# Decoder layer (retention, pooling, hierarchical experts): front half reordered, and the second LayerNorm's scale and shift on GpSimd

## The chip, the cores and the metric

One Trainium2 chip, all 8 NeuronCores; each core computes one sequence of the batch (2048 tokens of width 1024), and no core exchanges data with another. The metric is the device time of the slowest core in microseconds, one launch. Which core is slowest depends on its tokens: they are routed to experts, and the number of occupied overflow slots differs.

## What is computed

Cut from the reference; `ada` is six rows of 1024 per sequence, computed from the conditioning vector:

```python
ada = (silu(c) @ w_ada + b_ada)[:, None, :]
shift1, scale1, gate1, shift2, scale2, gate2 = jnp.split(ada, 6, axis=-1)
u = _layer_norm(x) * (1.0 + scale1) + shift1
q, k, v, g, p = jnp.split(u @ w_in, 5, axis=-1)          # five blocks of 512 columns
qr, kr = _rotary(q, cos, sin), _rotary(k, cos, sin) * 128 ** -0.5
r = _retention(qr, kr, v)                                # 4 heads of 128, chunks of 128, a state carried along
ret_out = silu(g) * (per-head LayerNorm of r) * ret_gn_w
pooled = _multi_scale_pool(p)                            # trailing means over 2, 4, 8, 16 tokens, less p
pool_out = einsum(pooled, w_pool) * pool_scale
mix = concat([ret_out, pool_out]) @ w_out
x = _layer_norm(ALPHA * x + gate1 * mix, ln1_w, ln1_b)
u2 = _layer_norm(x) * (1.0 + scale2) + shift2
y = _hier_moe(u2, ...)                                   # best of 4 groups, best 2 of its 8 gated-MLP experts
out = _layer_norm(ALPHA * x + gate2 * y, ln2_w, ln2_b)
```

## The kernel before

Each engine has a program of its own, written out by hand (`pe_prog`, `dve_prog`, `act_prog`, `pool_prog`, `sp_prog`), and runs it in order; the order is the program's, and semaphores join the engines. Tokens are worked in 16 tiles of 128 and, for the projections, in 4 blocks of 4 tiles.

**Head.** GpSimd's queue loads four of the twelve 512-column chunks of w_ada (1 MB each in SBUF, as bf16) and the five blocks of w_in (P, K, Q, V, G in this order, 1 MB each). SyncE's queue loads constants, the positions broadcast to 128 partitions (1 MB) and then x, a tile of 0.5 MB at a time, into two buffers, tile t after tile t-2 has been normalised (`v_xn`). Behind x3 come the pooling matrices `amat0`, `amat` and the mask (1 MB together, semaphore `d_amat`). ScalarE sums each tile and its squares (L644, L646), VectorE makes the statistics (L835 to L840), GpSimd takes the power -0.5 of one column (`root`, L1258), VectorE normalises to bf16 (L850). Then VectorE computes the rotary angles of blocks 0 and 1 (`ang`, L807 to L825, 17 operations on 128x512 each), and after that adds the bias to the w_ada chunks (L857 to L861), of which TensorE computes one at a time (L344, 32 matmuls) in PSUM bank 4. TensorE transposes the four tiles (L355) and ScalarE copies them with scale and shift to `uTb` (L656).

**Blocks.** For tile t of block b TensorE projects P (L366), K and Q of one head for the whole block (L376), and V and G of tile s = t-4 (L366), so retention runs one block behind. Bands (L392, L394) are the pooling means; `pool_block` (L402) multiplies by w_pool after the fourth tile, in four matmuls each of which waits for ScalarE's copy of the one ahead (L724). `perm` (L383) is the half rotation, VectorE multiplies by cosine and sine (L869, L871), GpSimd adds the two (L1263). Scores, state, and the norm of each head's output (L875 to L913) are VectorE's. At the end of a block come the next block's transposes and copies. The angles of blocks 2 and 3 are computed at tiles 1 and 3, a chunk of w_ada at every odd tile.

**Tail.** The last four retention chunks run alone, then four rows of `ada` are spread over all partitions (L513, L519 on TensorE, L743 on ScalarE) for gate1, scale2, shift2 and gate2, and w_out is multiplied by them (L971, L973).

**LayerNorm stage**, tile by tile: `out_proj` (L531, 16 matmuls), `h_sum` (L981: residual, with the row sum), squares on ScalarE (L749), `x1_in` and `x1_out` (L988, L993: first LayerNorm, two passes over 1024 columns), squares again (L754), `u2_in` and `u2_out` (L1003: add the mean, times the scale row; L1008: times the root, plus the shift row), store of u2 to DRAM as bf16 (L1319, GpSimd's queue), transposes in float32 (L540), copy (L760), router logits (L548, L1012). TensorE's order is transposes of t, out_proj of t+2, logits of t. At t = 1, 8 and 13 GpSimd's queue also starts loads of expert weights (L1309, 1.5 MB each, three of them at t = 1).

**Experts and end.** The router (L1037 on) makes slots of 256 tokens, 32 experts and up to 15 overflow slots; per slot a gather, two matmul stages, a scatter to `ytok` (L1352, L593, L607, L620, L1187, L1367). Then `ytok` is added to `acc` by DMA (L1373) and the final LayerNorm runs (L1211 to L1225), its output stored by SyncE's queue.

## Time and profile before

| | us |
|---|---|
| median of 3 runs (lowest to highest) | 1292.18 (1289.22 to 1309.66) |
| the profiled execution | 1292.09 |
| its span, core 1, the slowest | 1290.5 |
| spans of the eight cores | 1219.6 to 1290.5 |
| busy: TensorE, its weight loads, VectorE | 761.9, 518.3, 603.1 |
| busy: ScalarE, GpSimd | 302.6, 408.5 |

All rows are of core 1; PE is TensorE's matmuls, PEld its weight loads, DVE VectorE, ACT ScalarE, POOL GpSimd, SP SyncE. In a view by stages each line has a stretch in us from the span's start, its length, then the busy us (and the number of instructions) of PE, PEld, DVE, ACT and POOL, the granted TensorE clock as a share of 2.4 GHz, the mean busy share of the 16 DMA engines, and GB/s. In a timeline a line has the start, the us, the engine, the line of the kernel, the operation, output<-input by the program's names, the count, and in brackets the idle time ahead of it and what ended it. In the chain of waits a line is a piece of the path that ended last: start, us, what ran.

### The profile page before, as it was taken

Reading aid. Unit: us, or ns where it says so; the run is one execution under the profiler, and the core shown is the slowest. Engines: PE = TensorE matmul, PEld = TensorE weight load, DVE = VectorE, ACT = ScalarE, POOL = GpSimd, SP = SyncE. Lnnn points to the kernel's source line nnn. Section 1 sums busy time; section 2 is a strip of 40 time slices with the busy share of each in tenths; the row PEclk is TensorE's granted clock in tenths of the full one; section 3 lists DMA queues with packets and bytes.
Section 4 is the critical chain, followed back from the end, with each engine's and each line's share of the span. In section 5 each row is a group of like instructions: output and inputs, shape, how many; then the busy total and the mean of one; then the engine's idle time right before and its main releaser. Section 6 shows DMA issues by size and latency. Waiting matters only on the chain.

```text
span 1290.5 us, 16376 instructions; the slowest of 8 cores (1219.6 to 1290.5 us)
## 1 busy us (share of the span) xinstructions
PE 761.9 (59%) x5260; PEld 518.3 (40%) x5260; DVE 603.1 (47%) x1145; ACT 302.6 (23%) x462; POOL 408.5 (32%) x428
## 2 busy tenths in 40 slices
PE   0006679797983666566543496756778677884000
PEld 0003445454542443344332374544556455663000
DVE  0043667474656344554546342332334343443667
...
GB/s 165 182 171 13 98 50 83 35 75 33 1 112 20 33 111 142 65 107 49 83 66 0 66 112 199 186 179 200 170 187 197 206 194 210 162 75 109 250 292 175
DMA packets 46769, 156.99 MB, mean 122 GB/s; under 512 B 19290, under 2 KB 20058, under 8 KB 39392
## 3 DMA queue, kind: packets, MB, share of 16 engines
...
q14 instruction: 35, 0.29, 0.1%
...
## 4 chain that ended last, share of the span: by engine, by line
DMA 32%; PE 31%; DVE 16%; issue 11%; ACT 5%; POOL 2%; another core or an unknown queue 2%; DVEq 1%; SPq 0%; POOLq 0%; ACTq 0%
DMA ytok<-M 16%; PE pp L366 5%; PE pp L531 5%; DMA M<-u2d,M 5%; DMA M<-x 5%; PE pp L607 4%; PE pp L376 4%; DMA M<-ytok 4%; PE pp L540 2%; DMA u2d<-M 2%; DVE M L1187 2%; DVE M L1008 1%; PE pp L620 1%; ACT M L656 1%
## 5 line engine op out<-in xcount | busy, mean ns | idle before, releaser
L607 PE MATMUL pp<-M 128*128 128x256 bf16 x1504 | 204.9, 301 | 8.1 <-issue 6.8
L607 PEld LDWEIGHTS pp<-M 128*128 128x128 bf16 x1504 | 161.6, 109 | 43.2 <-issue 12.0
L1187 DVE SCALAR_TENSOR_TENSOR M<-pp,M,G 128x1024 f32<-128x1024 f32 x94 | 116.7, 1279 | 118.3 <-DMA ytok<-M 107.9
L1258 POOL TENSOR_TENSOR RC<-RC 128x1 f32<-128x1 f32 x64 | 67.6, 1056 | 298.6 <-DVE RC L837 298.3
L1367 POOL DMA_INDIRECT ytok<-M x94 | 95.1, 1012 | 207.8 <-DVE M L1187 188.4
L593 PE MATMUL pp<-RC,M 128*128 128x128 bf16 x752 | 67.2, 256 | 104.5 <-DMA M<-u2d,M 96.8
L776 ACT ACTIVATE M<-pp 128x1024 bf16<-128x1024 bf16 x47 | 48.1, 1024 | 284.5 <-PE pp L593 239.2
L593 PEld LDWEIGHTS pp<-RC,M 128*128 128x128 bf16 x752 | 57.8, 116 | 122.3 <-issue 117.8
L366 PE MATMUL pp<-M 128*128 128x512 bf16 x384 | 99.4, 408 | 12.7 <-ACT M L656 12.7
L1352 POOL DMA_INDIRECT M<-u2d,M x94 | 96.4, 1026 | 31.8 <-issue 24.0
L1202 DVE TENSOR_TENSOR M<-pp,M 128x512 bf16<-128x512 f32 x47 | 32.4, 690 | 148.0 <-PE pp L607 61.0
L1263 POOL TENSOR_TENSOR M<-M 128x512 bf16<-128x512 f32 x32 | 40.6, 1269 | 184.8 <-DVE M L871 184.4
L620 PE MATMUL pp<-M 128*128 128x512 bf16 x376 | 90.1, 379 | 5.0 <-issue 4.1
L531 PE MATMUL pp<-M 128*128 128x512 bf16 x256 | 83.7, 500 | 0.0
L540 PE MATMUL pp<-RC,M 128*128 128x128 f32 x128 | 31.0, 424 | 82.9 <-DVE M L1008 82.9
L344 PE MATMUL pp<-RC,M 128*128 128x1 bf16 x384 | 11.5, 164 | 103.1 <-DVE RC L861 85.2
L376 PE MATMUL pp<-M 128*128 128x512 bf16 x256 | 61.5, 383 | 0.0
L366 PEld LDWEIGHTS pp<-M 128*128 128x128 bf16 x384 | 38.2, 103 | 57.4 <-issue 23.8
L540 PEld LDWEIGHTS pp<-RC,M 128*128 128x128 f32 x128 | 25.1, 224 | 84.7 <-issue 84.7
L787 ACT ACTIVATE M<-pp 128x512 f32<-128x512 f32 x47 | 28.1, 597 | 119.3 <-PE pp L607 81.3
L344 PEld LDWEIGHTS pp<-RC,M 128*128 128x128 bf16 x384 | 11.2, 98 | 105.1 <-issue 103.5
L620 PEld LDWEIGHTS pp<-M 128*128 128x128 bf16 x376 | 36.4, 98 | 41.8 <-issue 8.8
...
## 6 DMA issues: line engine op xcount, KB each, us to landing
...
M<-w_in POOLq DMA_DIRECT2D x5, 1024.0 KB, 55.0
...
```

The source lines that it names most:

```text
L366: q = pe.matmul(pb(bk), lhsT=u[:, kc, ts], rhs=wsl[blk][:, kc, :], start=(kc == 0), stop=(kc == 7))
L376: q = pe.matmul(pb(bk), lhsT=wsl[which][:, kc, hsl[h]], rhs=u[:, kc, :], start=(kc == 0), stop=(kc == 7))
L531: q = pe.matmul(pb(2 * mp + hh), lhsT=cat[t][:, kc, :], rhs=wout[:, kc, hh * 512:(hh + 1) * 512], start=(kc == 0), stop=(kc == 7))
L540: q = pe.transpose(out=pb(2 + kc // 4)[:, (kc % 4) * 128:(kc % 4 + 1) * 128], in_=xn2[t % 2][:, kc * 128:(kc + 1) * 128], identity=ident)
L593: q = pe.transpose(out=pbb(a)[:, (k % 4) * 256 + tt * 128:(k % 4) * 256 + (tt + 1) * 128], in_=ug[sl[tt]][:, k * 128:(k + 1) * 128], ident ...
L607: q = pe.matmul(pb(2 + a)[:, fc * 256:(fc + 1) * 256], lhsT=ws[sl][:, k, fc * 128:(fc + 1) * 128], rhs=uTg[s % 2][:, k, :], start=(k == 0) ...
L620: q = pe.matmul(pb(4 + 2 * tt + hh), lhsT=hT[s % 2][:, fc, tt * 128:(tt + 1) * 128], rhs=w2s[sl][:, fc, hh * 512:(hh + 1) * 512], start=(f ...
L776: act.activation(out=uTg[s % 2][:, 0:4, :], in_=pbb(0).rearrange("p (k t) -> p k t", k=4), func=AF.Copy).then_inc(a_uTg, 1)
L1187: dve.scalar_tensor_tensor(out=yst[n % 4], in0=pp(2 + tt), scalar=gslot[:, col:col + 1], in1=gate_b, op0=ALU.mult, op1=ALU.mult).then_inc( ...
L1258: pool.tensor_tensor(out=stat[:, c0 + 3:c0 + 4], in0=stat[:, c0 + 3:c0 + 4], in1=negh[:, 0:1], op=ALU.pow).then_inc(g_rs, 1)
L1352: pool.indirect_dma_start(out=ug[b_], out_offset=None, in_=u2d, in_offset=bass.IndirectOffsetOnAxis(ap=gidx[:, col:col + 1], axis=0), boun ...
L1367: pool.indirect_dma_start(out=ytok, out_offset=bass.IndirectOffsetOnAxis(ap=sidx[:, col:col + 1], axis=0), in_=yst[n % 4], in_offset=None, ...
```

## The change

In the head x0 is loaded ahead of the constants and x1 to x3 into buffers of their own; the positions come in three parts; the angles of block 0 are computed first, those of block 1 after tile 0, those of blocks 2 and 3 by GpSimd in eight quarters at tiles 2 to 9. The next block's transposes and copies are spread over tile 3 of a block (`nxt_x`), `pool_out` works tile by tile, w_pool's scale moves into w_out, the w_ada chunks 4 to 11 are computed at tiles 3 to 7, gate1's row and the scaling of w_out in block 3. The last four retention chunks run in the first four passes of the LayerNorm stage, with the other gate rows; the second LayerNorm of a tile runs a pass (in passes 4 to 6 two tiles at once) behind its first. There VectorE only adds the mean and multiplies by the root (`u2_norm`); GpSimd multiplies by the scale row and adds the shift row. out_proj runs one tile ahead, ahead of the transposes. The last stage waits for `acc` in fours. Semaphores of the LayerNorm statistics are split by kind.

```diff
-        ada = [B((CAT + i * 2048) if i < 4 else (WO + (i - 4) * 2048), 2048, BF16, "p (k n) -> p k n", k=8) for i in range(6)]
+        ada = [B(CAT + i * 2048, 2048, BF16, "p (k n) -> p k n", k=8) for i in range(4)]
...
-        xin = [B(S0 + 4096 + i * 1024, 1024) for i in range(2)]
+        xin = [B(S0 + 4096 + i * 1024, 1024) for i in range(2)] + [B(S0 + 9472 + i * 1024, 1024) for i in range(2)]
...
-        pos_all = B(S0 + 16128, 2048, I32)
...
+        pos01 = B(S0 + 16128, 1024, I32)
+        pos23 = B(WO, 1024, I32)
+        t_dve = (B(S0 + 14080, 512, I32), B(S0 + 14592, 512), B(S0 + 15104, 512), B(S0 + 15616, 512))
+        t_pool = (B(WO + 1024, 512, I32), B(WO + 1536, 512), B(WO + 2048, 512), B(WO + 2560, 512))
+
+
+        ahome = (0, 1, 2, 3, 4, 5, 10, 11, 14, 15, 6, 7, 8, 9, 12, 13)
+        acc = [B(X + ahome[t] * 1024, 1024) for t in range(NT)]
...
+        ada_at = {3: [4], 4: [5], 5: [6, 7], 6: [8, 9], 7: [10, 11]}
+        x_count = lambda t: 16 if t < 4 else 16 * (t // 2)
+        x_slot = lambda t: t if t < 4 else t % 2
+        out_pair = lambda t: 1 if t <= 4 or t % 2 == 0 else 0
+
+
+        second = [[], [], [], [], [0, 1], [2, 3], [4, 5]] + [[m - 1] for m in range(7, 17)]
...
+                    nxt_x = i == 3 and b < 3
                     if t == 0:
                         pe.wait_ge(d_win[0], 16)
                     tok_proj(t, PB, (a_ptok, t + 1)).then_inc(mm_p, 1)
                     if b:
                         scores(s)
+                    if nxt_x and b:
+                        tok_proj(s, VB, (a_v, s + 1)).then_inc(mm_v, 1)
+                        tok_proj(s, GB, (a_sg, s + 1)).then_inc(mm_g, 1)
+                    if nxt_x:
+                        xT(b + 1, 0)
                     if t == 0:
                         pe.wait_ge(d_win[1], 16)
                     kq_proj(b, KB, i)
+                    if nxt_x:
+                        xT(b + 1, 1)
                     if t == 0:
-                        pe.wait_ge(d_amat, 48)
+                        pe.wait_ge(d_amat, 64)
                     band(t)
+                    if nxt_x:
+                        xT(b + 1, 2)
...
+                    pool_out(t)
...
+                    for j in ada_at.get(t, ()):
+                        ada_chunk(j)
+                    if t == 11:
+                        pe.wait_ge(v_ada, 12)
+                        gate_T(0, 4)
+                    if t == 12:
+                        gate_rows(0, (4, 3))
...
+            ring_banks = [0, 1]
             pe.wait_ge(v_wo, 8)
             pe.wait_ge(a_cathi, 16)
             out_proj(0)
-            out_proj(1)
-            pe.wait_ge(d_rc, 48)
-            for t in range(NT):
-                u2_T(t)
-                if t + 2 < NT:
-                    out_proj(t + 2)
-                logits(t)
+            for m in range(17):
+                if m < 4:
+                    s = 12 + m
+                    scores(s)
+                    tok_proj(s, VB, (a_v, s + 1)).then_inc(mm_v, 1)
+                    tok_proj(s, GB, (a_sg, s + 1)).then_inc(mm_g, 1)
+                    kv(s)
+                    ret_out(s)
+                if m + 1 < NT:
+                    out_proj(m + 1)
+                if m < 4:
+                    roT(12 + m - 1)
+                    if m:
+                        gate_T(m, 4)
+                        gate_rows(m, (4, 4))
+                if m == 4:
+                    roT(15)
+                    pe.wait_ge(d_rc, 48)
+                for u in second[m]:
+                    u2_T(u)
+                for u in second[m]:
+                    logits(u)
...
+            def u2_norm(t):
+                dve.wait_ge(g_rs[2], t + 1)
                 if t >= 2:
                     dve.wait_ge(d_u2[t % 2], 16 * (t // 2))
                     dve.wait_ge(mm_u2T, t - 1)
-                dve.scalar_tensor_tensor(out=xn2[t % 2], in0=acc[t], scalar=st2(t, 2), in1=sc2_b, op0=ALU.add, op1=ALU.mult).then_inc(v_p2, 1)
-
-            def u2_out(t):
-                dve.wait_ge(g_rs, rs_l2(t))
-                dve.wait_ge(v_p2, 2 * t + 2)
-                dve.scalar_tensor_tensor(out=xn2[t % 2], in0=xn2[t % 2], scalar=st2(t, 3), in1=sh2_b, op0=ALU.mult, op1=ALU.add).then_inc(v_u2, 1)
+                dve.tensor_scalar(out=xn2[t % 2], in0=acc[t], scalar1=st2(t, 2), scalar2=st2(t, 3), op0=ALU.add, op1=ALU.mult).then_inc(v_p2, 1)
...
+            for m in range(18):
+                s = 12 + m
+                if m < 4:
+                    norm_in(s - 1)
+                if m < NT:
+                    h_sum(m)
+                if m < 4:
+                    ret_in(s)
+                for u in second[m][:1] if m < 17 else []:
+                    u2_in(u)
+                if m < 4:
+                    norm_out(s - 1)
+                if m < NT:
+                    x1_sums(m)
+                for u in second[m][:1] if m < 17 else []:
+                    u2_norm(u)
+                if m < NT:
+                    if m == 0:
+                        dve.wait_ge(a_ln1w, 1)
+                        dve.wait_ge(d_ln1, 32)
+                    x1_in(m)
+                if m < 4:
+                    state(s)
+                if m < NT:
+                    x1_out(m)
+                if m < 4 and m:
+                    adaT_copy(m)
+                if m == 3:
+                    norm_in(15)
+                    norm_out(15)
+                for u in second[m][1:] if m < 17 else []:
+                    u2_in(u)
+                    u2_norm(u)
+                if m == 4:
+                    dve.wait_ge(d_rc, 48)
+                for u in second[m - 1] if m else []:
+                    lg_add(u)
...
-                dve.wait_ge(d_acc[n // 2], 32)
+                dve.wait_ge(d_acc[n // 4], 64)
...
+            def ang_quarter(b, part):
+
+                t_pi, t_posf, t_rr, t_nf = t_pool
+                bs = slice(b * 512, (b + 1) * 512)
+                dst, off = ((sn_all, 0.0), (cs_all, 0.25))[part // 2]
+                n = 17 * (b - 2) + 1 + 8 * (part // 2)
+                if part == 0:
+                    if b == 2:
+                        pool.wait_ge(d_pos[2], 16)
+                        pool.wait_ge(d_const, 32)
+                    pool.tensor_copy(out=t_posf, in_=pos23[:, (b - 2) * 512:(b - 1) * 512]).then_inc(g_trig, 1)
+                if part % 2 == 0:
+                    pool.wait_ge(g_trig, n)
+                    pool.tensor_scalar(out=t_rr, in0=t_posf, scalar1=invf[:, 0:1], scalar2=off, op0=ALU.mult, op1=ALU.add).then_inc(g_trig, 1)
+                    pool.wait_ge(g_trig, n + 1)
+                    pool.tensor_copy(out=t_pi, in_=t_rr).then_inc(g_trig, 1)
+                    pool.wait_ge(g_trig, n + 2)
+                    pool.tensor_copy(out=t_nf, in_=t_pi).then_inc(g_trig, 1)
...
-            for t in range(NT):
-                root(64 + t * 4)
-                root(128 + t * 4)
-                pool.wait_ge(v_u2, t + 1)
-                pool.dma_start(out=u2d[t * 128:(t + 1) * 128, :], in_=xn2[t % 2]).then_inc(d_u2[t % 2], 16)
-                if t == 1:
+            for m in range(17):
+                if m < 4:
+                    g_root(12 + m - 1)
+                for u in second[m][:1]:
+                    root(128 + u * 4, 2, u)
+                if m < NT:
+                    root(64 + m * 4, 1, m)
+                if m == 3:
+                    g_root(15)
+                for u in second[m][1:]:
+                    root(128 + u * 4, 2, u)
+                for u in second[m]:
+                    if u == 0:
+                        pool.wait_ge(a_row, 6)
+                    pool.wait_ge(v_p2, u + 1)
+                    pool.tensor_tensor(out=xn2[u % 2], in0=xn2[u % 2], in1=sc2_b, op=ALU.mult).then_inc(g_u2, 1)
+                    pool.wait_ge(g_u2, 2 * u + 1)
+                    pool.tensor_tensor(out=xn2[u % 2], in0=xn2[u % 2], in1=sh2_b, op=ALU.add).then_inc(g_u2, 1)
+                    pool.wait_ge(g_u2, 2 * u + 2)
+                    pool.dma_start(out=u2d[u * 128:(u + 1) * 128, :], in_=xn2[u % 2]).then_inc(d_u2[u % 2], 16)
+                if m == 6:
                     pool.wait_ge(mm_roT, 16)
-                    for s in range(3):
-                        load_w(s)
-                if t in (8, 13):
-                    pool.wait_ge(mm_o, t)
-                    load_w(3 if t == 8 else 4)
+                    for n in range(3):
+                        load_w(n)
+                if m in (9, 14):
+                    pool.wait_ge(mm_o, m - 1)
+                    load_w(3 if m == 9 else 4)
...
+            def x_load(t):
+                if t in (4, 5):
+                    sp.wait_ge(v_xn, t - 3)
+                elif t > 5:
+                    sp.wait_ge(v_xn, t - 1)
+                sp.dma_start(out=xin[x_slot(t)], in_=x[t * 128:(t + 1) * 128, :]).then_inc(d_x[x_slot(t)], 16)
+
+            x_load(0)
             sp.dma_start(out=ident, in_=c_ident).then_inc(d_const, 16)
             sp.dma_start(out=sm, in_=c_small).then_inc(d_const, 16)
-            sp.dma_start(out=permf, in_=c_perm).then_inc(d_const, 16)
-            sp.dma_start(out=pos_all, in_=pos.partition_broadcast(128)).then_inc(d_pos, 16)
-
-            def x_load(t):
-                if t >= 2:
-                    sp.wait_ge(v_xn, t - 1)
-                sp.dma_start(out=xin[t % 2], in_=x[t * 128:(t + 1) * 128, :]).then_inc(d_x[t % 2], 16)
-
-            for t in range(4):
+            sp.dma_start(out=pos01[:, 0:512], in_=pos[:, 0:512].partition_broadcast(128)).then_inc(d_pos[0], 16)
+            for t in range(1, 4):
                 x_load(t)
+            sp.dma_start(out=permf, in_=c_perm).then_inc(d_amat, 16)
             sp.dma_start(out=amat0.rearrange("p g t -> p (g t)"), in_=c_amat[:, 0:512]).then_inc(d_amat, 16)
             sp.dma_start(out=amat.rearrange("p k g t -> p (k g t)"), in_=c_amat[:, 512:1536]).then_inc(d_amat, 16)
+            sp.dma_start(out=pos01[:, 512:1024], in_=pos[:, 512:1024].partition_broadcast(128)).then_inc(d_pos[1], 16)
             sp.dma_start(out=maskT.rearrange("p h c -> p (h c)"), in_=c_mask).then_inc(d_amat, 16)
-            for t in range(4, NT):
+            x_load(4)
+            x_load(5)
+            sp.dma_start(out=pos23, in_=pos[:, 1024:2048].partition_broadcast(128)).then_inc(d_pos[2], 16)
```

## Rows read from the trace of the kernel before

**Rows 1.** The view by stages, core 1

```profile
0.00:119.80 119.80, 13.43 (x177) 9.19 (x178) 24.94 (x58) 18.64 (x29) 11.72 (x22) 1.00 0.77 143
119.80:173.10 53.30, 34.76 (x245) 20.58 (x244) 35.99 (x68) 25.76 (x44) 13.45 (x14) 0.87 0.36 80
173.10:240.80 67.70, 56.88 (x424) 34.32 (x425) 39.47 (x114) 36.54 (x61) 17.54 (x18) 0.93 0.28 63
240.80:308.80 68.00, 57.31 (x429) 34.57 (x429) 40.94 (x116) 35.20 (x60) 17.57 (x18) 0.93 0.23 52
308.80:364.60 55.80, 53.46 (x393) 31.72 (x393) 30.58 (x92) 19.20 (x33) 13.21 (x11) 0.96 0.00 1
364.60:432.80 68.20, 40.97 (x228) 27.60 (x229) 32.99 (x93) 16.09 (x25) 5.63 (x6) 0.70 0.29 62
432.80:661.90 229.10, 142.90 (x641) 91.50 (x640) 117.03 (x226) 52.94 (x81) 50.03 (x59) 0.73 0.42 88
...
722.80:1177.50 454.70, 343.08 (x2630) 253.82 (x2631) 174.45 (x187) 77.05 (x95) 218.56 (x225) 0.86 0.86 167
1177.50:1290.50 113.00, 0.68 (x4) 0.10 (x1) 68.13 (x114) 19.45 (x33) 41.00 (x35) 0.51 0.82 232
```

**Rows 2.** The chain that ended last, 0 to 135 us: start, us, what

```profile
4.32 37.84 DMA M<-x
...
63.84 11.34 DMA M<-x
```

**Rows 3.** The timeline, 0 to 125 us: start, us, instruction, idle before it

```profile
80.99 0.42 DVE L807 CAST M<-M 128x512 f32<-128x512 int32 x1
...
103.03 0.99 PE L344 MATMUL pp<-RC,M 128*128 128x1 bf16 x32 [84.80 <-DVE RC L861]
```

**Rows 4.** The view of one line, L1251, the loads of w_in

```profile
DMA to landing us min/median/max: 41.7/55.0/68.7
```

**Rows 5.** The chain, all of the span: K projections of tiles 6 and 7

```profile
205.08 1.73 PE pp L376 x8
...
219.03 1.73 PE pp L376 x8
```

**Rows 6.** The same chain: the gate rows' matmuls

```profile
429.09 3.75 PE pp L519 x16
```

**Rows 7.** The timeline, a tile of the LayerNorm stage

```profile
550.65 1.94 PE L540 MATMUL pp<-RC,M 128*128 128x128 f32 x8 [4.91 <-DVE M L1008]
550.81 0.58 POOL L1319 DMA_DIRECT2D u2d<-M  x1 [2.90 <-DVE M L1008]
...
552.38 5.27 PE L531 MATMUL pp<-M 128*128 128x512 bf16 x16
...
557.49 1.87 PE L548 MATMUL pp<-RC,M 128*128 128x36 f32 x16
557.84 1.22 DVE L981 SCALAR_TENSOR_TENSOR M<-M,pp 128x1024 f32<-128x1024 f32 x1 [3.99 <-PE pp L531]
...
559.85 1.28 DVE L1003 SCALAR_TENSOR_TENSOR M<-M,RC 128x1024 f32<-128x1024 f32 x1
559.97 1.57 POOL L1258 TENSOR_TENSOR RC<-RC 128x1 f32<-128x1 f32 x1 [8.00 <-DVE RC L837]
...
564.27 1.94 PE L540 MATMUL pp<-RC,M 128*128 128x128 f32 x8 [4.91 <-DVE M L1008]
```

**Rows 8.** Views of single lines: ns min/median/max, first and last start

```profile
L1263 POOL TENSOR_TENSOR M<-M x32: 1257/1270/1281, 123.7 to 360.9; 128x512 bf16<-128x512 f32 x32
...
L850 DVE TENSOR_SCALAR M<-M,RC x16: 803/811/1293, 45.4 to 283.8; 128x1024 bf16<-128x1024 f32 x16
...
L1258 POOL TENSOR_TENSOR RC<-RC x64: 545/1153/1570, 37.8 to 1281.9; 128x1 f32<-128x1 f32 x64
```

**Rows 9.** The chain: a store of u2 behind weight loads

```profile
478.90 25.54 DMA u2d<-M
```

**Rows 10.** The timeline: the first addition of the last stage

```profile
1199.01 1.23 DVE L1211 SCALAR_TENSOR_TENSOR M<-M 128x1024 f32<-128x1024 f32 x1 [19.37 <-DMA M<-ytok]
```

479 lines of the change are left out of this document (240 added, 239 removed).

## The prediction, made before the change was run

> **What bounds the kernel now.** I read the stages first [rows 1]. The program splits at four places: the first pooling matmul at 119.8 us, the end of tile 15's projections at about 364.6, the first output projection at 432.8, the router at 661.9. From there the expert stage (722.8 to 1177.5) keeps the DMA engines at 0.86 and the final LayerNorm runs to 1290.5. The profiled execution took 1292.1 us, so 1.6 us lie outside the span, and it stands on the median of the runs (1292.2); the sum is made against it.
>
> Ahead of 119.8 TensorE works 13.4 us. The chain of waits shows why: x tile 1 lands at 42.2 us, and the last stretch of the chain is tile 3, landing at 75.2 [rows 2]. Tile 2 and 3 are asked for only when tile 0 and 1 have been normalised, and the SP queue carried the 1 MB broadcast of positions first. Then VectorE computes the angles of blocks 0 and 1, from 81.0 on, and TensorE, which has waited 84.8 us, gets its second w_ada chunk at 103.0 [rows 3].
>
> In blocks 1 to 3 TensorE is the bound: 56.9 of 67.7 us, 57.3 of 68.0, 53.5 of 55.8 [rows 1]. The K projections of tiles 6 and 7 lie 13.95 us apart, so four steady tiles are 55.8 us; the rest of a block, 12 us, is the turn to the next (four pooling matmuls one by one, transposes, eight ScalarE copies), before tile 8 starts at 240.8 [rows 1, 5]. From 364.6 to 432.8 the last four retention chunks and four gate rows run with TensorE at 41 of 68.2 us. From 432.8 every tile costs 13.62 us (transposes at 550.65 and 564.27) and no engine is full: it is a ring through TensorE's order, transposes, `out_proj(t+2)`, h_sum, the passes of L1003, L988 and L1008, next transposes [rows 1, 7].
>
> **Head.** After the edit x0 is ahead of the constants and x1 to x3 wait for no buffer; positions are cut to a quarter. By 42.2 us the SP queue had brought about 2.1 MB beside the weight loads (perm 0.06, positions 1, two x tiles 1), some 50 KB per us [rows 2]. x3 now ends 2.3 MB of that queue: about 46 us, normalised by 50. `ang(0)` (11 us, half of the 22 between 81.0 and 103.0 in [rows 3]) fits behind the first landings. Chunks 1 to 3 of w_ada, transposes and uT copies take 10.9 us as they do now (103.0 to 113.9). P could start at 61. But `band(0)` and the cast of permb want all of `d_amat`, now four loads behind x3 and a quarter of positions: 3.6 MB at 50 KB per us is 72 us, somewhat less as the weight loads run out beside it; the Q weights, third of five loads that are issued in the first 6 us and land 42 to 69 us later [rows 4], give about 61. So the first pooling matmul comes at 70 instead of 119.8. Bounds: 61, if the queue runs faster once the weights thin out, and 90, if it is slower. I take 70: **49.8 us gained**.
>
> **Block 0** (53.3 us [rows 1]). It loses two of the three angle steps that VectorE does inside it or its turn, keeps one (`ang(1)`, 11 us after tile 0), and the turn is threaded into tile 3. Of its 53.3 us TensorE works 34.8, partly below full clock. I take 34.8 less about 4 for the clock, plus 11 of `ang(1)`: **42, 11 gained** (35 to 53). Blocks 2 and 3 of the angles go to GpSimd in eight quarters of four or five 128x512 operations. Only sums of two tiles show in the trace, 1.27 us [rows 8]; one-input forms I bound by 0.4 and 1.3. A quarter is then 3 to 6 us beside two rotations (2.5) and roots: 9.5 at most in a tile of 13.95, hidden; uncovered in tiles 2 and 3 it costs up to 2 us each.
>
> **Blocks 1 to 3.** Block 1: 55.8 for four tiles, 3.5 for the transposes that stay work of TensorE, five more w_ada chunks than now at about 1 us (L344: 32 of them in 0.99 [rows 3]), and 6 for loads: chunks 8 and 9, then 10 and 11, are asked for when their slots come free one tile (14 us) ahead, and a pair needs some 20. GpSimd also waits there for the chunk, and the rotations behind it. 70 against 67.7: **2.3 lost** (62 to 76). Block 2: 55.8 + 3.5 less its two chunks, 57.4 against 68.0: **10.6 gained**. Block 3: no turn, no chunks; eight wout passes of 1.28 us are added to VectorE, which is busy 30.6 of 55.8 [rows 1]. 56: nothing. `w_out` is loaded at tile 10, needed at 13, hidden.
>
> **Retention tail, gates, LayerNorm stage** (68.2 + 229.1 = 297.3 us). Four passes now take a retention chunk and an output projection each. In such a pass VectorE's queue holds norm_in, h_sum, ret_in, norm_out, x1, state, then adaT; TensorE's gate rows wait for adaT and `scores` stands behind them. One set of gate matmuls is 3.8 us [rows 6]; with scores and VectorE's work of a pass (some 9 us) that is about 14. Four passes and a second norm_in and norm_out at the end: 60 (50 to 68).
>
> Passes 4 to 6 take two tiles of the second LayerNorm. GpSimd computes the root of the second ahead of the first multiplication, and that root waits for VectorE to finish x1_out (about 9 us into the pass); then two times multiply, add, store. A sum of two 128x512 tiles takes 1.27 us, so 128x1024 is about 2.5 [rows 8]; 5 for both, 0.6 for the store: 11.2 for two. 20.5 per pass, **62** (45 to 75).
>
> Passes 7 to 16: VectorE loses one pass of 1.28 us per tile, and the other becomes a one-input tensor_scalar (0.81, the row of L850 [rows 8]). GpSimd's own work is 5 + 0.6 + two roots of 0.55 to 1.57 = 6.7 to 8.7. The dependence spans two passes: transposes 1.94, copy and waits 1.6, logits 2.0, out_proj 5.3 (VectorE's h_sum and ScalarE's square behind it, 2.6), sums and root 1.2, the normalising and x1 passes ahead of the multiplication 2.6, 5 for GpSimd: 21.4 to 22.5 for two, **10.7 per tile, 107** [rows 7]. One-input gain and GpSimd's price are uncertain from 8.7 (its own pace) to 13.6 (today's).
>
> The weights: three loads start at pass 6 on the GpSimd queue. A store issued 13 us after them landed 25.5 later, 38 us from their issue [rows 9]. The tile that needs its buffer is 2.6 passes away, 28 us: 10 of stall, where 13.6 us passes gave 3. Draining the last tile: 10. Sum 60 + 62 + 107 + 10 + 10 = 249: **48.3 gained** (203 to 291).
>
> The port that VectorE and GpSimd share shows here: a root on one column takes 0.55 us at best [rows 8] and 1.57 when L1003 (1.28 us, two SBUF operands) has started 0.12 ahead [rows 7], and L850 goes from 0.81 to 1.29 [rows 8]. VectorE's start comes first in the ring as I have written it: the multiplication waits 2.6 for two x1 passes. The Trainium skill (SBUF — State Buffer, Who interferes with whom) says that a VectorE instruction with two SBUF inputs and a GpSimd one that reads SBUF exclude each other for the whole instruction, and that the order of issue decides which blocks. The trace agrees where VectorE is first (the 1.57), and L850's 1.29 is the other order. By that rule an x1 pass that comes behind a multiplication waits up to 2.5 us more, once in a ring of two passes: 1.25 per tile over ten, and 1190 in place of 1178.
>
> **Last stage.** `d_acc` waits for four tiles in place of two. The first add waits 19.4 us [rows 10]; two more tiles arrive some 6 us later (16 in the 50 us until 1247). Later stalls belong to the other load. +4 (0 to 8). Router (60.9) and experts (454.7) have the same code and DMA order; the front is equal on all cores and the slowest one is decided behind it.
>
> Sum: 70 + 42 + 70 + 57.4 + 56 + 249 + 60.9 + 454.7 + 117 = 1177.0, and 1.6 outside: **1178 us**.
>
> **The rivals.** (a) GpSimd's own pace decides: passes 7 to 16 at 9 (90), pairs at 15 (45), first four 52, stall and drain 16: 203, so 1132. For it: ScalarE and VectorE have slack, and a busier TensorE may be granted more than 0.73. Against: the ring through out_proj. Chance 0.27. (b) The ring keeps today's 13.6 us although two passes are unloaded: 60 + 3 x 25 + 136 + 20 = 291: 1220. For it: with GpSimd in the ring four engines are passed in turn. 0.15. (c) The head stays bound by its loads and the first pooling matmul comes at 95: 1203. For it: DMA share 0.77 over the head. 0.10. (d) Slower: GpSimd's passes are stretched by VectorE's as the root is, 0.55 to 1.57, a factor of 2.8. Two at 6.9, store and roots, and a wait for x1 of about 3: 20 per tile, 40 per pair: 60 + 120 + 200 + 20 = 400, so 1329. It decides against the kernel from about 19 us per tile. Against: 1 us was added, not a factor, and rotations never exceed 1.28. 0.02. (e) The new order doesn't take hold: a wait on GpSimd in block 1 or a store keeps old gaps and all but the head's gain is lost, 1242. 0.06. My forecast: 0.40.
>
> **How the numbers follow.** About 2% (26 us) is what a measurement here tells from no change, 1266 and 1318 being the marks. The forecast's terms and (a), (b), (c) lie between 1125 and 1230; (d), (e) stay out. Faster 0.96, same 0.02, slower 0.02.
>
> **What would show it.** First pooling matmul near 70 us, held by `amat` or mask; tile 4's P near 112, tile 8's near 182, tile 12's near 239; router near 545; transposes 10.7 us apart with the release coming from GpSimd's addition; that addition near 2.5 us; final add waiting some 25. Wrong if one of GpSimd's additions exceeds 5 us, if passes 4 to 6 cost 30 each, or if the expert stage's 454.7 us move by over 10.

## The result and the profile after

The changed kernel took 1231.3 us (median of 10 runs; before: 1293.5 on the same chips), a ratio of 0.9518 with a 95% interval of 0.948 to 0.9556. It is faster, and outside the forecast: 1178 us was predicted, with a range to 1230. The profiled execution took 1226.2 us with a span of 1224.2 on core 1. In some executions of every kernel the cores of a die run at a lower granted clock and take longer: ratios leave these out, and the profiles of three runs below (early angles, both front edits, late loads) caught one, so that only their front is read, where core 1's block 0 is within 2.5 us of the cores of the undisturbed die.

The view by stages of the changed kernel, core 1, cut at the same places as [rows 1]: first pooling matmul, tile 4's, 8's and 12's P, `out_proj(0)`, passes 0 to 3, 4 to 6, 7 to the router, router, experts, last stage. Columns as there.

```profile
0.00:80.70 80.70, 13.33 (x176) 8.99 (x177) 15.47 (x42) 18.38 (x30) 10.90 (x22) 0.95 0.98 177
80.70:145.30 64.60, 34.48 (x224) 21.51 (x225) 27.58 (x49) 25.71 (x44) 16.00 (x17) 0.80 0.39 93
145.30:221.40 76.10, 64.77 (x602) 39.90 (x600) 38.85 (x108) 35.29 (x61) 39.62 (x40) 0.89 0.52 98
221.40:284.00 62.60, 54.87 (x384) 32.16 (x382) 39.80 (x113) 35.23 (x62) 29.87 (x29) 0.97 0.26 56
284.00:341.20 57.20, 53.03 (x361) 31.65 (x360) 43.37 (x110) 22.48 (x39) 15.05 (x13) 1.00 0.04 8
341.20:402.80 61.60, 53.09 (x303) 28.13 (x303) 44.52 (x135) 23.80 (x42) 12.59 (x11) 0.92 0.21 72
402.80:466.00 63.20, 39.57 (x168) 31.06 (x169) 30.58 (x49) 12.70 (x18) 40.67 (x31) 0.64 0.28 58
466.00:593.40 127.40, 85.95 (x377) 57.07 (x377) 67.15 (x117) 28.88 (x44) 84.37 (x55) 0.70 0.56 111
593.40:655.40 62.00, 18.47 (x99) 14.95 (x100) 37.03 (x80) 1.76 (x3) 22.06 (x24) 0.67 0.06 14
655.40:1110.00 454.60, 350.59 (x2632) 255.40 (x2630) 175.26 (x187) 77.16 (x95) 217.08 (x224) 0.85 0.86 167
1110.00:1224.20 114.20, 0.00 (x0) 0.00 (x0) 67.45 (x114) 19.45 (x33) 40.47 (x35) 0.51 0.83 230
```

Against the forecast, stage by stage: head 80.7 (70), block 0 64.6 (42), block 1 76.1 (70), block 2 62.6 (57.4), block 3 57.2 (56), tail with gates and LayerNorm 252.2 (249), router 62.0 (60.9), experts 454.6 (454.7), last stage 114.2 (117). The differences add up to 47.2, all of the way from 1177.0 to 1224.2. The first four carry 44.6 of it, block 0 alone 22.6.

Block 0 is read in the timeline of ScalarE, VectorE and TensorE (start, us, instruction, idle before it in brackets). The second line is x tile 5, which comes late; then VectorE's angles of block 1 from 99.76 to 110.3; then ScalarE's sines, which waited for them, and only behind those tile 1's copy of P, for which TensorE has stood 20.27 us.

```profile
88.86 1.06 ACT L675 ACTIVATE M<-M 128x1024 bf16<-128x1024 f32 x1 [1.59 <-DMA M<-x]
96.57 1.06 ACT L675 ACTIVATE M<-M 128x1024 bf16<-128x1024 f32 x1 [5.32 <-DMA M<-x]
99.76 0.43 DVE L861 CAST M<-M 128x512 f32<-128x512 int32 x1
109.71 0.69 DVE L879 TENSOR_TENSOR M<-M 128x512 f32<-128x512 f32 x1
110.49 0.63 ACT L723 ACTIVATE M<-M 128x512 f32<-128x512 f32 x1 [11.54 <-DVE M L879]
111.55 0.58 ACT L747 ACTIVATE M<-pp 128x512 f32<-128x512 f32 x1
112.38 0.76 PE L395 MATMUL pp<-M 128*128 128x128 f32 x2 [20.27 <-ACT M L747]
```

Loads in the same kernel: the issue of x tiles 4 and 5 (SP's queue), that of w_ada chunks 4 to 6 (GpSimd's), and the first pooling matmul, held by the mask.

```profile
36.84 7.92 SPq L1502 DMA_DIRECT2D M<-x  x2
58.03 1.64 POOL L1320 DMA_DIRECT2D M<-w_ada  x3 [5.76 <-PE pp L347]
80.71 2.04 PE L395 MATMUL pp<-M 128*128 128x128 f32 x8 [10.64 <-DMA M<-mask]
```

Tile 4 is asked for at 37 us and used at 89, at a DMA share of 0.98 over the head (0.77 before [rows 1]); behind x tile 3 (its square ran at 47.9) the SP queue brought 1.3 MB until the mask at 80.5, 40 KB per us; tiles 4 and 5 stand behind that mask in the same queue.

GpSimd's angle operations, in the view of lines with their shapes (count, busy us, mean ns, idle before): L1353 is the two-step multiply and add, L1362 and L1366 the comparisons.

```profile
L1362 POOL TENSOR_SCALAR M<-M 128x512 f32<-128x512 f32 x4 | 6.9, 1728 | 0.0
L1366 POOL TENSOR_SCALAR M<-M 128x512 f32<-128x512 f32 x4 | 6.0, 1502 | 0.6 <-POOL M L1364 0.6
L1353 POOL TENSOR_SCALAR M<-M,RC 128x512 f32<-128x512 f32 x4 | 2.8, 692 | 0.4 <-POOL M L1350 0.4
```

And one pass of the LayerNorm stage, answering to [rows 7]. L1045 and L1050 are the x1 passes on VectorE (1.28 us each when alone), L1432 and L1434 GpSimd's multiplication and addition (2.34 alone), L554 the transposes.

```profile
546.63 0.81 DVE L1063 TENSOR_SCALAR M<-M,RC 128x1024 f32<-128x1024 f32 x1
547.36 1.28 DVE L1045 SCALAR_TENSOR_TENSOR M<-M,RC 128x1024 f32<-128x1024 f32 x1
547.59 3.26 POOL L1432 TENSOR_TENSOR M<-M 128x1024 f32<-128x1024 f32 x1
548.74 3.18 DVE L1050 SCALAR_TENSOR_TENSOR M<-M,RC 128x1024 f32<-128x1024 f32 x1
550.99 3.15 POOL L1434 TENSOR_TENSOR M<-M 128x1024 f32<-128x1024 f32 x1
552.08 1.06 ACT L797 ACTIVATE M<-M 128x1024 bf16<-128x1024 f32 x1 [6.20 <-DVE M L1050]
554.53 1.06 PE L554 MATMUL pp<-RC,M 128*128 128x128 f32 x8 [2.35 <-POOL M L1434]
559.50 3.25 POOL L1432 TENSOR_TENSOR M<-M 128x1024 f32<-128x1024 f32 x1
```

Here GpSimd and VectorE take turns. L1432 starts 0.23 behind L1045; what is left of L1045 (1.05) and 2.34 make 3.39, and it takes 3.26. L1050 starts while L1432 runs, ends 1.07 after it, and has 1.28 to do; L1434 ends 2.22 after L1050, and has 2.34 to do. This tile costs 11.9 us (547.59 to 559.50), 10.7 forecast. Over the stage it is a little more: the multiplications of passes 7 and 16 start at 465.14 and 580.85, nine tiles apart, 12.0 us each without the 7.6 us for which VectorE stands behind a late store.

The one-input pass L1063 runs ahead of GpSimd's in these passes. In passes 4 to 6, where the second tile of a pair finds GpSimd already multiplying, it does not keep its 0.81 us (2.75 here, 2.62 twice more):

```profile
405.52 2.33 POOL L1432 TENSOR_TENSOR M<-M 128x1024 f32<-128x1024 f32 x1
405.66 2.75 DVE L1063 TENSOR_SCALAR M<-M,RC 128x1024 f32<-128x1024 f32 x1 [0.79 <-POOL RC L1328]
```

The first addition of the last stage, answering to [rows 10]: it waits 24.76 us, "some 25" as forecast.

```profile
1136.22 1.23 DVE L1284 SCALAR_TENSOR_TENSOR M<-M 128x1024 f32<-128x1024 f32 x1 [24.76 <-DMA M<-ytok]
```

### The profile page after: what moved, and what is told of

Its sections match the earlier page's. It is cut to its first block, busy times and chain, and to the rows that moved or that the text cites. A ratio compares the mean times of both kernels' runs of the same rounds, so it can differ in the third digit from the quotient of the medians.

```text
span 1224.2 us, 16534 instructions; the slowest of 8 cores (1163.6 to 1224.2 us)
## 1 busy us (share of the span) xinstructions
PE 768.1 (63%) x5308; PEld 520.8 (43%) x5308; DVE 587.1 (48%) x1095; ACT 300.8 (25%) x470; POOL 528.7 (43%) x494
## 3 DMA queue, kind: packets, MB, share of 16 engines
q0 software_dynamic: 35168, 117.66, 51.8%
## 4 chain that ended last, share of the span: by engine, by line
DMA 34%; PE 25%; DVE 13%; POOL 12%; issue 10%; ACT 3%; another core or an unknown queue 1%; DVEq 1%; SPq 0%; POOLq 0%; ACTq 0%
DMA ytok<-M 18%; PE pp L638 6%; DMA M<-u2d,M 4%; PE pp L369 4%; DMA M<-x 4%; DMA M<-ytok 4%; POOL M L1434 3%; POOL M L1432 3%; PE pp L379 3%; DMA u2d<-M 2%; PE pp L651 2%; DVE M L1260 2%; PE pp L624 1%; DMA M<-w_ada 1%
## 5 line engine op out<-in xcount | busy, mean ns | idle before, releaser
L638 PE MATMUL pp<-M 128*128 128x256 bf16 x1504 | 211.4, 307 | 7.1 <-issue 6.1
L638 PEld LDWEIGHTS pp<-M 128*128 128x128 bf16 x1504 | 164.2, 111 | 44.5 <-issue 9.8
L1328 POOL TENSOR_TENSOR RC<-RC 128x1 f32<-128x1 f32 x64 | 58.6, 915 | 196.7 <-DVE RC L891 196.4
L624 PEld LDWEIGHTS pp<-RC,M 128*128 128x128 bf16 x752 | 56.7, 114 | 119.6 <-issue 115.4
L379 PE MATMUL pp<-M 128*128 128x512 bf16 x256 | 63.4, 393 | 0.0
L563 PE MATMUL pp<-RC,M 128*128 128x36 f32 x256 | 50.6, 376 | 14.6 <-ACT M L803 14.6
L369 PEld LDWEIGHTS pp<-M 128*128 128x128 bf16 x384 | 38.5, 104 | 46.8 <-issue 14.6
L563 PEld LDWEIGHTS pp<-RC,M 128*128 128x128 f32 x256 | 49.7, 299 | 17.5 <-issue 17.5
L554 PE MATMUL pp<-RC,M 128*128 128x128 f32 x128 | 24.7, 357 | 51.2 <-POOL M L1434 51.2
L651 PEld LDWEIGHTS pp<-M 128*128 128x128 bf16 x376 | 36.6, 98 | 43.3 <-issue 10.3
L1432 POOL TENSOR_TENSOR M<-M 128x1024 f32<-128x1024 f32 x16 | 45.7, 2856 | 10.0 <-DVE M L1063 9.1
```

Source lines behind the costliest of these rows:

```text
L369: q = pe.matmul(pb(bk), lhsT=u[:, kc, ts], rhs=wsl[blk][:, kc, :], start=(kc == 0), stop=(kc == 7))
L379: q = pe.matmul(pb(bk), lhsT=wsl[which][:, kc, hsl[h]], rhs=u[:, kc, :], start=(kc == 0), stop=(kc == 7))
L563: q = pe.matmul(pb(bk)[:, 0:36], lhsT=u2f[t % 2][:, kc, :], rhs=wr_sb[:, kc, :], start=(kc == 0), stop=(kc == 7))
L624: q = pe.transpose(out=pbb(a)[:, (k % 4) * 256 + tt * 128:(k % 4) * 256 + (tt + 1) * 128], in_=ug[sl[tt]][:, k * 128:(k + 1) * 128], ident ...
L638: q = pe.matmul(pb(2 + a)[:, fc * 256:(fc + 1) * 256], lhsT=ws[sl][:, k, fc * 128:(fc + 1) * 128], rhs=uTg[s % 2][:, k, :], start=(k == 0) ...
L651: q = pe.matmul(pb(4 + 2 * tt + hh), lhsT=hT[s % 2][:, fc, tt * 128:(tt + 1) * 128], rhs=w2s[sl][:, fc, hh * 512:(hh + 1) * 512], start=(f ...
```

## The experiments

Ratios are to the kernel before on the same chip; the changed kernel's is 0.9518. Stage times are of core 1 where nothing else is said. The changed kernel's ratio was not taken again beside them: between chips, under the same code, core 1 took 542 to 569 us from the first expert to the end (596 in the profile with late loads); so the front and the LayerNorm stage are read by their own stages, and the ratio comes second.

**Block 0, ScalarE's order.**

```
-                    if t == 0:
+                    if t == 2:
                         sin_part(1)
```

> The changed kernel, with ScalarE's sines for block 1 taken after tile 2 instead of after tile 0; VectorE's angles for block 1 stay after tile 0. Block 0 (first pooling matmul to tile 4's P) took 64.6 us, 22.6 more than I had forecast. Theory S (ScalarE's order is what costs: its sines wait 11.5 us for VectorE's angles and tile 1's copy of P stands behind them): tile 1's pooling matmul comes about 12 us earlier, and tile 4's P 5 to 12 us earlier, at 133 to 140 instead of 145.3. Theory V (VectorE's queue costs: 10.6 us of angles, behind sums that wait for x tile 5): tile 1's copy comes earlier, but tile 1's rotations still stand behind the angles, so tile 4's P stays within 4 us, 141 to 147. Total: 1219 to 1226 by S, 1227 to 1232 by V.

Measured: 0.948 (0.9436 to 0.9524). Block 0 took 59.1 us, 5.5 less (58.2 to 60.8 over the cores, against 64.6 to 66.6); tile 4's P came at 140.6, just past the edge of S's 133 to 140. Tile 1's pooling matmul came at 99.8 instead of 112.4. So ScalarE's order was worth 5 to 6 us of the 22.6, and more than half of the 12.6 us that tile 1 gained were lost again further on, as V has it.

**Block 0, the angles ahead of the loop.** `ang(1)` stands ahead of the wait for `d_amat` in VectorE's program, and the second quarter of positions is loaded behind x tile 3.

> The changed kernel, with the second quarter of the positions loaded right behind x tile 3 and VectorE's angles for block 1 computed ahead of the loop, where VectorE idles from 58 to 80 us in the changed kernel. If the step that failed is the place of these angles (both S and V say so), the first pooling matmul stays at 80 to 82, and tile 4's P comes 15 to 25 us earlier, at 120 to 130; total 1206 to 1216. If block 0's excess lies in its loads instead (x tiles 4 and 5 late behind the mask, w_ada), tile 4's P stays within 5 us of 145.3 and the total above 1226.

Measured: 0.9423 (0.9324 to 0.9522). Block 0 53.1 us, tile 4's P at 135.0: 11.5 of the 22.6 us, less than the 15 to 25 expected. Something else holds the rest.

**The head, the mask on its own semaphore.**

```
-pe.wait_ge(d_amat, 64)          # and dve.wait_ge(d_amat, 64)
+pe.wait_ge(d_amat, 48)          # mask: d_mask, waited for in ret_in(0)
```

> The changed kernel, with the retention mask (last of four loads that share a semaphore) on a semaphore of its own that only its reader waits for; order of the loads unchanged. The first pooling matmul waits for three loads instead of four: at 66 to 74 instead of 80.7. Theory V: block 0 is then still held by x tile 5 (landed at 96.6) and the angles behind it, so of some 10 us at most 3 reach tile 4's P; total 1228 to 1232. Theory that the head's wait passes through: all 10 reach the end, 1219 to 1223.

Measured: 0.9451 (0.941 to 0.9493). First pooling matmul at 71.6 (67.4 to 71.6 over the cores), block 0 76.0; tile 4's P at 147.6, where it was at 145.3. On core 1 nine microseconds of head were given back whole, as theory V had it. Over the eight cores the median of the first pooling matmul is 12 us earlier (69.3 against 81.3) and that of tile 4's P 2.5 (144.0 against 146.5; up to 7 earlier on single cores), still in V's "at most 3". The ratio speaks the other way: it is what the second theory expected (1222.5 us on the scale of the forecast), though its interval touches that of the changed kernel. So most of the head's wait did not pass through block 0, and whether some of it reaches the end stays open.

> Both edits together, angles of block 1 early and mask on its own semaphore. The edits add up or more: first pooling matmul at 68 to 76 (VectorE's angles may now be what is late), tile 4's P at 108 to 122, total 1196 to 1208. If they don't add up because x tile 5 holds the block wherever the angles stand: as the early angles alone, within 4 us.

Measured for both: 0.938 (0.9331 to 0.943). Head 73.3, block 0 60.3, tile 4's P at 133.6: as the early angles alone within 1.4 us. The edits don't add up, and 108 to 122 missed. What both runs have in common is x tile 5, used at 95.9 here, with ScalarE waiting 8.96 and 5.57 us for x.

```profile
87.98 1.06 ACT L675 ACTIVATE M<-M 128x1024 bf16<-128x1024 f32 x1 [8.96 <-DMA M<-x]
95.94 1.06 ACT L675 ACTIVATE M<-M 128x1024 bf16<-128x1024 f32 x1 [5.57 <-DMA M<-x]
```

**Loads that nobody needs yet.** On top of both edits, `win_load(3)`, `win_load(4)` and `ada_load(4)` to `(6)` move behind GpSimd's `rot(0)`. The profile has them at 1 MB each, 5 in all, not the 10 of the text below; the w_ada chunks had been issued at 58 us.

> The kernel with both front edits (angles of block 1 ahead of the loop, mask on its own semaphore), and besides it the last two w_in loads and the w_ada chunks 4 to 6 (some 10 MB, all first needed in tile 3 or later) are issued behind tile 0's first rotation instead of in the first 52 us. The trace so far: x tiles 4 and 5 are asked for at 38 and 45 us and land near 88 and 97, beside a DMA share of 1.0 until 97 us; with both edits tile 4's P came at 133.6 (core 1), not 110 to 122, with ScalarE waiting for x. Theory L (those loads starve x 4 and 5, and block 0 waits for x 5): x 5 lands by 80, tile 4's P at 112 to 122, total 1190 to 1200 on the scale where the kernel before is at 1284. Rival (block 0 is held by its own ring of copies, rotations and normalising, x lands in time for nothing): tile 4's P stays at 129 to 134. Rival (the late loads are late for their users): block 1 grows from 76 us by what block 0 gains.

Measured: 0.928 (0.9217 to 0.9344). Tile 4's P at 122.1, block 0 51.7, block 1 75.1, so nothing was given back. ScalarE waits for neither of the two tiles now:

```profile
74.31 1.05 ACT L675 ACTIVATE M<-M 128x1024 bf16<-128x1024 f32 x1
76.59 1.04 ACT L675 ACTIVATE M<-M 128x1024 bf16<-128x1024 f32 x1
```

Theory L holds: 11.5 us of tile 4's P were x tiles 4 and 5, starved by five early loads (119.5 to 126.3 over the cores, against 126.3 to 134.6 with both edits alone). It does not end there. The next tile, 6, is asked for when tile 4 is normalised, and by then the five loads have been issued:

```profile
81.81 2.60 SPq L1505 DMA_DIRECT2D M<-x  x2
95.70 1.06 ACT L675 ACTIVATE M<-M 128x1024 bf16<-128x1024 f32 x1 [9.98 <-DMA M<-x]
```

Tile 1's copy of P stands behind this wait in ScalarE's queue, and TensorE's wait for that copy is 8.2 us. The starving was moved from tile 5 to tile 6, and became shorter. An order that spares tile 6 too was not run.

**Blocks 1 and 2, no angles on GpSimd.** The quarters and their sines are left out; blocks 2 and 3 use the angles of blocks 0 and 1.

> The changed kernel without the angles and sines of blocks 2 and 3 (GpSimd's eight quarters and ScalarE's sines for them are left out, blocks 2 and 3 use the angles of blocks 0 and 1). The changed kernel's chain of waits names GpSimd's quarters in blocks 1 and 2, which I had counted as hidden. If they are on the path: block 1 (76.1 us) 3 to 6 shorter, block 2 (62.6) 4 to 7 shorter, total 1211 to 1216 (before at 1284). If TensorE's own work and clock bound these blocks: each within 1.5 us of now, total 1220 to 1224.

Measured: 0.9374 (0.9317 to 0.943). The view by stages, blocks 1 and 2:

```profile
145.80:214.70 68.90, 60.40 (x600) 37.89 (x598) 35.86 (x107) 34.25 (x59) 20.07 (x22) 0.98 0.58 108
214.70:272.30 57.60, 53.16 (x383) 31.50 (x381) 37.88 (x112) 34.15 (x59) 16.14 (x17) 1.00 0.27 61
```

Block 1 is 7.2 us shorter on core 1 (67.0 to 71.7 over the cores, against 74.6 to 76.9; between the medians some 5), block 2 5.0 (57.6 to 60.4 against 62.3 to 65.3). TensorE's granted clock goes from 0.89 to 0.98 in block 1, with less waiting. GpSimd works 19.6 us less in block 1 and 13.7 less in block 2 (39.62 to 20.07, 29.87 to 16.14), so its work comes back in the time at 37% here, neither hidden nor in full. The run leaves out ScalarE's sines too; the last run below keeps them, and block 2 is as short there.

**The second LayerNorm back on VectorE**, in the new order:

```
+ u2_in:   dve.scalar_tensor_tensor(xn2, acc, st2(t,2), sc2_b, add, mult)
+ u2_norm: dve.scalar_tensor_tensor(xn2, xn2, st2(t,3), sh2_b, mult, add)
- pool.tensor_tensor(xn2, xn2, sc2_b, mult); pool.tensor_tensor(xn2, xn2, sh2_b, add)
```

> The changed kernel's whole order, with the second LayerNorm's two passes back on VectorE (GpSimd keeps the roots and the store). This takes the two parts of the change apart. Passes 7 to 16 took 11.9 us each with GpSimd multiplying and adding. Theory G (GpSimd's passes cost 5.6 of 11.9 in the ring and are stretched beside VectorE from 2.33 to 3.25, but VectorE's two passes would cost it 1.7 us of its busiest queue): 11.0 to 13.0 us per pass, total within 12 us of the changed kernel, 1210 to 1234 (before at 1284). Rival (the move to GpSimd is what made the stage faster): passes return to 13.6, stage 15 to 25 longer, total 1237 to 1247. Rival (the reorder made it, GpSimd costs): passes at 9 to 10.5, total 1195 to 1208.

In the runs of this stage pass 4 is counted from the start of `out_proj(4)` and pass 7 from that of `out_proj(7)`; in the changed kernel these are at 388.5 and 446.5 us, earlier than the cuts at 402.8 and 466.0 in the view above.

Measured: 0.9143 (0.9086 to 0.92). From pass 4 to the router 161.1 us in place of 204.8 (passes 4 to 6, then 7 and on):

```profile
386.90:429.90 43.00, 33.36 (x174) 24.34 (x171) 30.41 (x64) 13.40 (x21) 14.54 (x13) 0.76 0.26 62
429.90:548.10 118.20, 85.37 (x433) 57.42 (x433) 74.86 (x144) 32.66 (x50) 37.10 (x43) 0.76 0.68 133
```

The third theory is the right one, and by more than it expected (0.931 to 0.941): tiles of 7.7 to 9.9 us, and GpSimd's half of the change costs 43.7 us. VectorE has two longer passes a tile to do and is not even busier: 105.3 us from pass 4 to the router, where it was 106.7 in the changed kernel, as there the time that its passes stand beside GpSimd's is recorded as theirs. A tile in its timeline, every pass at its own length:

```profile
513.56 1.28 DVE L1067 SCALAR_TENSOR_TENSOR M<-M,RC 128x1024 f32<-128x1024 f32 x1 [0.20 <-POOL RC L1332]
514.76 1.28 DVE L1045 SCALAR_TENSOR_TENSOR M<-M,RC 128x1024 f32<-128x1024 f32 x1
515.37 0.58 POOL L1434 DMA_DIRECT2D u2d<-M  x1 [1.32 <-DVE M L1067]
516.15 1.28 DVE L1050 SCALAR_TENSOR_TENSOR M<-M,RC 128x1024 f32<-128x1024 f32 x1
517.02 1.04 PE L554 MATMUL pp<-RC,M 128*128 128x128 f32 x8
```

**GpSimd's half alone, in the old order:**

> The kernel before, with only the split of the second LayerNorm taken over: VectorE normalises in one tensor_scalar, GpSimd multiplies and adds, in the old order of tiles. In that order GpSimd computes the next tile's root behind its own addition and store, so its 4.7 to 6.5 us come into the ring of 13.6 us. Theory: 16 to 19 us per tile, total 40 to 85 slower than before, 1324 to 1369 (before at 1284), so that GpSimd's part pays only in the new order. Rival (its part pays by itself): tiles at 12 to 13.5, total 1265 to 1284.

Measured: 1.0385 (1.0346 to 1.0425), slower. A tile takes 17.1 us instead of 13.6. All 32 of GpSimd's passes take 2.34 here, so 3.5 us a tile are lost in this order without any collision. Its timeline shows two lone passes and, on one queue behind them and the store, the root for which VectorE's L993 waits 6.85 us:

```profile
603.80 2.34 POOL L1319 TENSOR_TENSOR M<-M 128x1024 f32<-128x1024 f32 x1 [2.56 <-DVE M L1006]
606.28 2.34 POOL L1321 TENSOR_TENSOR M<-M 128x1024 f32<-128x1024 f32 x1
609.77 0.57 POOL L1256 TENSOR_TENSOR RC<-RC 128x1 f32<-128x1 f32 x1
610.51 1.28 DVE L993 SCALAR_TENSOR_TENSOR M<-M,RC 128x1024 f32<-128x1024 f32 x1 [6.85 <-POOL RC L1256]
```

**Half of it.** VectorE normalises and multiplies by `sc2_b`, GpSimd adds `sh2_b`.

> The changed kernel, with the multiplication by the scale row back on VectorE (a two-tile product behind its normalising pass, 1.28 us) and only the addition of the shift row on GpSimd. From passes 4 to the router the changed kernel took 204.8 us (core 1), with both steps on VectorE it took 161.1. Theory P (each GpSimd pass costs the ring its own 2.33 to 3.25 us, and VectorE is the cheaper place for each): about half of the 43.7 us comes back, 178 to 188, total 0.929 to 0.940 of the kernel before. Theory X (what costs is above all GpSimd's multiplication meeting VectorE's x1 passes, which stretches both by 0.9 and 1.9 us; the addition is left alone then): more than two thirds comes back, 161 to 175, total 0.916 to 0.928. Rival (VectorE's queue is the dearer one by now, three passes for the second LayerNorm): under a quarter, over 194, total 0.942 or more.

Measured: 0.9318 (0.9253 to 0.9383); pass 4 to the router 185.3 us, 19.5 of the 43.7 back, 45%. Theory P. L1050 still takes 3.18 in this kernel, now beside the addition; there is one collision a tile as long as one GpSimd pass is left.

**Apart.** `dve.wait_ge(g_u2, 2 * t - 1)` ahead of L1050's counterpart (L1052), for t of 7 and above.

> The changed kernel; in passes 7 to 15 VectorE's second x1 pass waits until GpSimd's multiplication is done, so that the two never run at once. Today they start 1.2 us apart and take 3.26 and 3.18 us instead of 2.33 and 1.28. Theory A (they exclude each other piece by piece, and the stretch is the price of the overlap): multiplication 2.33, x1 pass ends within 0.6 us of today's end, tiles stay at 11.6 to 12.3 us, total within 8 us of the changed kernel (ratio 0.945 to 0.958). Theory B (the stretch is waste, work done apart is faster): tiles 10.8 to 11.5 us, total 0.938 to 0.946. Rival (the wait is a new serial step): tiles above 12.6 us, ratio above 0.958.

Measured: 0.9521 (0.9478 to 0.9564). From pass 7 on 140.4 us in place of 146.8 on core 1, 144.7 against 146.1 on core 7; 5.3 of core 1's 6.4 are one store stall, between tiles 8 and 9. Tiles 11.2 to 12.3 us. Passes in its timeline:

```profile
529.10 1.28 DVE L1045 SCALAR_TENSOR_TENSOR M<-M,RC 128x1024 f32<-128x1024 f32 x1
529.33 3.25 POOL L1434 TENSOR_TENSOR M<-M 128x1024 f32<-128x1024 f32 x1
532.68 3.46 DVE L1052 SCALAR_TENSOR_TENSOR M<-M,RC 128x1024 f32<-128x1024 f32 x1 [2.31 <-POOL M L1434]
532.72 2.34 POOL L1436 TENSOR_TENSOR M<-M 128x1024 f32<-128x1024 f32 x1
```

The edit did not do what its text says: the multiplication still meets the first x1 pass, and the second x1 pass now meets the addition. The total came out as theory A says, but A's multiplication of 2.33 did not. What it shows is that moving the collision changes next to nothing: one x1 pass and one GpSimd pass take about 3.5 us together wherever they meet. In the new order a case with GpSimd's passes and no collision was not tried, so the share of the stretch in the 43.7 us stays open; 45% for one pass of two fits the passes' own length.

**The order of GpSimd's second root** (behind the first tile's store in passes 4 to 6):

> The changed kernel, with GpSimd's root for the second tile of a pair (passes 4 to 6) taken behind the first tile's multiplication, addition and store instead of ahead of them. If that root holds GpSimd: passes 4 to 6 go from 21.1 to 16 to 18.5 us each, 8 to 15 us in all, total 1209 to 1216 where before is at 1284. If VectorE's second normalising then waits for the root behind the addition, nothing is gained: 20 to 22 us each.

Measured: 0.9492 (0.9413 to 0.957). Passes 4 to 6 56.6 us in place of 58.0. 1.4 us gained where the first reading expected 8 to 15: the second reading is right.

**All that helped:**

> All edits that helped: angles of block 1 ahead of the loop, mask on its own semaphore, late w_in and w_ada loads, second LayerNorm on VectorE. If they lie in different stages and add up: tile 4's P at 119 to 125, router 45 to 70 us earlier than in the changed kernel (593.4), at 523 to 548, total 0.892 to 0.904 of the kernel before. If the earlier front is given back (the expert weights then meet other loads): above 0.908.

Measured: 0.8939 (0.8806 to 0.9071), against 0.9518 of the changed kernel. Tile 4's P at 120.2, router at 524.3, 69 us earlier, as expected of edits that lie in different stages. Its block 0:

```profile
68.40:120.20 51.80, 33.07 (x225) 20.31 (x224) 18.45 (x32) 25.85 (x45) 17.83 (x21) 0.90 0.74 143
```

**The quarters on VectorE**, in the same tiles:

> As the kernel with all helpful edits, with the angle quarters of blocks 2 and 3 computed by VectorE (2.6 us a quarter by its own 10.6 us for four) in place of GpSimd (4.3 to 6.2 a quarter), in the same tiles. Leaving the quarters out made block 1 some 5 to 7 and block 2 3 to 5 us shorter. If their price is the time that rotations stand behind them on one queue: half of that comes back, 4 to 7 us in all, 0.003 to 0.006 of the kernel before. If VectorE is the tighter queue in blocks 1 and 2: 2 to 8 us slower than with GpSimd.

Measured: 0.9027 (0.8938 to 0.9116). Block 1 80.8 us against 72.9 (80.8 to 82.1 over the cores against 72.9 to 76.1), block 2 64.4 against 62.5 (63.4 to 64.5 against 62.3 to 65.4, no difference). The intervals of the ratios overlap, those of block 1 don't: VectorE is the tighter queue there, and a quarter that is half as long costs more on it, behind rotations, masks and norms.

**The quarters sooner**, tiles 0 to 7:

> As the kernel with all helpful edits, with GpSimd's eight angle quarters after tiles 0 to 7 instead of 2 to 9, and ScalarE's sines after tiles 4 and 8. If a quarter costs what its tile lacks in slack: block 1 stays (four quarters as now), block 2 loses its two and gets 3 to 5 us shorter, block 0 with four quarters instead of two gets 0 to 5 longer; the end is 0 to 4 us earlier. If block 0 has no slack left, 2 to 6 us later.

Measured: 0.8939 (0.8898 to 0.898). Block 2 57.7 us, 4.8 less (57.4 to 57.7 over the cores); block 0 54.1 against 51.8, block 1 76.3 against 72.9 (75.5 and 76.1 on core 7). Block 2 still has its sines and is as long as in the run without angles (57.6): what it loses is GpSimd's quarters. The total shows no difference to the kernel with all edits, whose ratio is the same.

## Why the prediction was wrong

**The step that failed is block 0**: "I take 34.8 less about 4 for the clock, plus 11 of `ang(1)`: 42". It took 64.6. Three things in it were wrong. I charged `ang(1)` to VectorE alone, where three things stood in a row: x tile 5, for which VectorE's sums wait; the angles behind it on VectorE; the sines behind these on ScalarE, ahead of tile 1's copy, for which TensorE waits. Moving the angles gave 11.5 us. I had no term for x tiles that come late: with the mask loose, holding back five loads gave another 11.5. And the 4 us for the clock did not come: TensorE is busy 34.48 us at a granted clock of 0.80, where it was 34.76 at 0.87.

What is left is more than the 10 us over my 42, as the angles are no longer in it: my own terms leave 31 for block 0 without them, and it took 51.7. TensorE is busy 33.1 of 51.8 us in the kernel with all edits. Of its waits there 8.9 us are for tile 1's copy of P, behind the load of x tile 6, 7.1 for VectorE's products of the rotation and 2.7 for a normalised tile.

**Head.** The step is right in kind (mask named as the releaser, fourth load behind x tile 3), its size too small: 40 KB per us behind x tile 3 instead of the 50 and more that I counted on, 80.7 in place of 70. The run with the mask apart shows that most of these 10 us would have been lost in block 0 anyway, since x tile 5 held it: the term that I lacked was "x tile 5, 97 us", and I had no row for it.

**GpSimd's angle quarters.** "9.5 at most in a tile of 13.95, hidden" failed. The quarters' length was within my bounds (4.3 and 5.8 us of work), but I compared a sum with a period, where rotations wait for their place in the queue: some 5 us in block 1 (7.2 on core 1), 3 to 5 in block 2. That is the miss of these two terms (6.1 and 5.2): without the quarters the blocks took 68.9 and 57.6, where I had 70 and 57.4. One price was wrong too: one-input forms "between 0.4 and 1.3", where a comparison takes 1.50 to 1.94. The Trainium skill (GPSIMD Engine Reference, Engine selection) puts one-input operations at roughly line rate and two-input ones at about half VectorE's; the trace agrees with the second (2.34 against 1.28) and not with the first for comparisons (1.50 and 1.73 against VectorE's 0.43), while the multiply-and-add takes 0.69 (VectorE 0.49).

**LayerNorm stage.** 252.2 against 249 looks right and is so in part by luck. By its parts: passes 0 to 3 61.6 (60), 4 to 6 63.2 (62), ten late tiles at 12.0 (10.7), the store stall 7.6 (10), and nothing left for the last tile's drain (10), which is in the ten. The tile's 13 us too few were made up by 12 too many in stall and drain. The rows that I had listed for two tiles add up to 22.2, and I took the low end of my range, 21.4. What the rows lacked is the time that the passes stand beside each other. The rule of the Trainium skill that I had priced beside the forecast (SBUF — State Buffer, Who interferes with whom) gave 1.25 a tile, near the 1.3 missed: here the trace agrees that the two kinds of pass exclude each other, with 3.18 for an x1 pass of 1.28 and 3.26 for a product of 2.34. It does not agree with "once in a ring of two passes": every tile of passes 7 to 15 has three such meetings. I should have taken it into the sum. Of rival (d), GpSimd's passes stretched as the root is, the kind came true and the size did not: a factor of 1.4, where it had 2.8.

**What the forecast never asked.** It read the change as one thing. Both halves have signs of their own: the order with both passes on VectorE stands at 0.9143, GpSimd's half adds 4.1% to it, and 3.9% to the old order. I had written "VectorE loses one pass of 1.28" as a gain, though VectorE was never full, and put 5 us of GpSimd into the ring in its place. My own terms said 5 in, 1.7 out. Rival (a) came to nothing; (b) and (c) did not occur; (e), all lost but the head, gave 1242, near in time and wrong in its cause: the old gaps went, new ones came. None of the three signs that I had named for being wrong appeared (additions of at most 3.15 us, 21 for a pass of 4 to 6, the expert stage within 0.1): they watched the LayerNorm stage and the experts, and the loss was in the front.
